# Placing the 512-column operands of an eight-core encoder kernel at multiples of 512 bytes

## The chip, the cores and the metric

The kernel runs on all 8 cores of one Trainium2 chip. Each core runs the same program on its own data, and no core waits for another. The time is device microseconds of the slowest core; lower is better.

## The reference

Two layers over 512 tokens of width 1024, in float32. Each layer is FFN, attention, FFN, and a gated per-layer input:

```python
h = h + 0.5 * swiglu(rmsnorm(h), w_ffn_in[i, 0], w_ffn_out[i, 0])     # 1024 -> 2 x 2816 -> 1024
h = h + diff_attention(rmsnorm(h), ...)          # layer 0: 8 heads, every token sees every token
h = h + neighbourhood_attention(rmsnorm(h), ...) # layer 1: a window of the 8 x 64 token grid
h = h + 0.5 * swiglu(rmsnorm(h), w_ffn_in[i, 1], w_ffn_out[i, 1])
h = h + sigmoid(rmsnorm(h) @ w_ple_gate[i] + b) * (p[i] @ w_ple_proj[i])
```

## The kernel before

Each core makes 64 of the 512 tokens of the output. To do so it needs more tokens in the early stages than in the late ones, so the program has three widths.

**All 512 tokens (FULL).** The first FFN of layer 0 (`ffn_in_pe`, `ffn_out_pe` with `f == 0`) and the keys and values of the first attention work on all 512 tokens. Activations stand with features in the partitions and tokens along the columns. Each is split into two float32r parts, high and low: `x_hi`, `x_lo` (8 tiles of 512 columns) for the normed input, `act_hi`, `act_lo` (22 tiles) for the hidden activation. Each weight chunk (128 partitions x up to 1024 columns, 8 blocks of 128) is loaded into `w_raw`, ScalarE makes `w_hi` from it (line 494), and VectorE or GpSimd makes `w_lo` (line 499). A block of weights is the stationary operand, a tile of the activation the moving one (the streamed one), and three products make one block:

```python
538         def block_high(pe, bank, n, b, x, first):
539             hi = w_buf[PLACE[n][0]][1][:, b * P:(b + 1) * P]
540             pe.matmul(ps[:, bank, :], hi, x[0], start=first, stop=False)
541             pe.matmul(ps[:, bank, :], hi, x[1], start=False, stop=False)
...
545             return pe.matmul(ps[:, bank, :], lo, x[0], start=False, stop=last)
```

There are 592 such blocks, so 1776 matmuls of 512 columns: 352 blocks in the input product of the FFN, 176 in its output product, and 64 for the keys. In the values of the first attention (`values_pe`, lines 1123 to 1125) the roles are exchanged: a 128-column piece of `x_hi` or `x_lo` is stationary, and `w_hi` or `w_lo` is streamed, with 512 columns (96 matmuls) or 256 (192 matmuls). The scores (`scores_a_pe`, line 1292) stream `k_hi` and `k_lo`, 64 partitions x 512 columns, 96 matmuls.

**A window of 184 tokens (WIN).** From the output of the first attention on, the other FFN of layer 0 and the first of layer 1 work on 184 tokens. High and low parts lie side by side in one row of 368 columns (`xw`, `xw_g`, `act_w`), and a block is two matmuls: `w_hi` against all 368 (line 533), then `w_lo` against the first 184 (line 534). There are 1056 such pairs.

**64 tokens (own).** The last FFN, the projection and the gate take unsplit float32 weights as the streamed operand (line 1798, 512 columns), and 64 tokens as the stationary one.

**Order of the work.** Each engine's instructions are written out by hand, with semaphores between them. The sync engine's queue issues the weight loads in the order of the chunks, each as soon as its place is free. The places are triples of 3 x 4096 bytes per partition (`w_raw`, `w_hi`, `w_lo`): four of them, 0 to 3, before the middle of the program, eight from the windowed FFNs on (triples 4 to 7 take the memory of `h`, `x_hi`, `x_lo`).

**Placement.** All tensors in SBUF are placed by hand. `place` puts a tensor at a cursor and moves the cursor on by its row, rounded up to 32 bytes; `triple(i, cur)` places three rows of 4096 bytes:

```python
228         def place(name, shape, dt, at=None):
229             cur = cursor if at is None else at
230             t = nc.alloc_sbuf_tensor_at(name, shape, dt, offset=cur[0])
231             cur[0] += -(-int(np.prod(shape[1:])) * 4 // 32) * 32
...
269         extra = [cursor[0]]
270         h = place("h", (P, DT, S), F32)
271         x_hi = place("x_hi", (P, DT, S), F32R)
272         x_lo = place("x_lo", (P, DT, S), F32R)
273         for i in range(RING, RING_WIN):
274             triple(i, extra)
275         assert extra[0] == cursor[0]
276         shared = cursor[0]
```

The first triple begins at byte 16512 of a partition, that is 32 x 512 + 128, and every row and every 128-column block of a triple is a multiple of 512 bytes long. Before line 269 the cursor has come to 78272 = 152 x 512 + 448. Everything behind it (`h`, `x_hi`, `x_lo`, triples 4 to 7, then at `shared` the activations `act_hi`, `act_lo`, `act_w`, `xw` and the tensors of attention and of the last stages, which lie over one another) takes its start from there.

Of the kernel before, what the change touches and what calls it, by code (L numbers as in the profile page):

```python
# [219 lines left out]
def trunk(nc, ins, out):  # L220
    base = (nc.sbuf_base + 31) // 32 * 32
    with ExitStack() as ctx:
# [3 lines left out]
        cursor = [base]  # L226

        def place(name, shape, dt, at=None):
            cur = cursor if at is None else at
            t = nc.alloc_sbuf_tensor_at(name, shape, dt, offset=cur[0])  # L230
            cur[0] += -(-int(np.prod(shape[1:])) * 4 // 32) * 32
            return t
# [33 lines left out]
        sum_sq = place("sum_sq", (P, S), F32)  # L266
        square = [place(f"square{i}", (P, S), F32) for i in range(2)]
        side = [place(f"side{i}", (P, W), F32) for i in range(N_SIDE)]
        extra = [cursor[0]]
        h = place("h", (P, DT, S), F32)  # L270
        x_hi = place("x_hi", (P, DT, S), F32R)
# [7 lines left out]
        c = [shared]  # L279
# [12 lines left out]
        c = [shared]  # L292
        v_a = place("v_a", (P, 4, D), F32, c)
        o_a = place("o_a", (P, DT, W), F32, c)
        c = [shared + max(c[0] - shared, FT * W2 * 4 + (DT * W + DT * W2) * 4)]
        qk_a = [place(f"qk_a{i}", (P, KQ), F32, c) for i in range(2)]
        sq_a = [place(f"sq_a{i}", (P, KQ), F32, c) for i in range(2)]
        y2_a = place("y2_a", (P, KQ), F32, c)
        k_hi = place("k_hi", (P, S), F32R, c)
        k_lo = place("k_lo", (P, S), F32R, c)  # L300
        q_hi = place("q_hi", (P, W), F32R, c)
# [7 lines left out]
        c = [shared + (4 * D + DT * W2) * 4]  # L309
# [4 lines left out]
        c = [shared]  # L314
# [2007 lines left out]
```

How the kernel before makes its waits and increments, by code:

```python
        def split_wait(eng, n):  # L466
            eng.wait_ge(lo_dve if n in BY_DVE else lo_pool, LO_COUNT[n])
# [13 lines left out]
        def split_hi(act, upto):  # L482
            while Ahead.hi <= min(upto, N_SPLIT - 1):
                n = Ahead.hi
                Ahead.hi += 1
                if CHUNKS[n][1]:
                    continue
                i, size = PLACE[n][0], CHUNKS[n][0] * P
                act.wait_ge(w_in[PLACE[n]], 16 * TURN[n])
                if HI_BEFORE[n] is not None:
                    act.wait_ge(chunk_done, HI_BEFORE[n] + 1)
                act.copy(w_buf[i][1][:, 0:size], w_buf[i][0][:, 0:size]).then_inc(hi_ready, 1)
# [1 line left out]
        def low(eng, n, done):  # L496
            i, size = PLACE[n][0], CHUNKS[n][0] * P
            eng.wait_ge(hi_ready, HI_COUNT[n])
            eng.tensor_tensor(w_buf[i][2][:, 0:size], w_buf[i][0][:, 0:size],
                              w_buf[i][1][:, 0:size].bitcast(F32), ALU.subtract
                              ).then_inc(done, 1)
# [19 lines left out]
        def weights_wait(pe, n):  # L521
            if CHUNKS[n][1]:
                pe.wait_ge(w_in[PLACE[n]], 16 * TURN[n])
            else:
                split_wait(pe, n)
# [21 lines left out]
        def side_copy(act, key, src):  # L547
            i = SIDE[key]
            if i >= N_SIDE:
                act.wait_ge(side_used, i - N_SIDE + 1)
            width = int(np.prod(src.shape[1:]))
            dst = side[i % N_SIDE][:, 0:width]
            if len(src.shape) == 3:
```

## Time and profile before

| what | value |
|---|---|
| time, median of 2 runs | 1056.67 us (1056.23 and 1057.12) |
| the profiled execution's own time | 1056.28 us |
| its span on the slowest core (core 1) | 1054.5 us |
| spans of the 8 cores | 1046.5 to 1054.5 us |
| TensorE matmul busy | 1023.0 us, 97% of the span |
| chain of work that ended last | PE 85%, DMA 7%, DVE 3%, ACT 3% |

The span is the time from the first to the last instruction of a core; 1.8 us of the profiled execution lie outside of it. Matmuls are pipelined: a new one starts before the last has ended, so the mean duration of a matmul (about 390 ns for 512 columns) is not what it costs. Its cost is the time from its start to the start of the next one, which the timeline shows.

### The profile page before, as it was taken

The page shows a single profiled execution, that of the slowest core. Times are in us where ns is not written, and L with a number is a line of the kernel's source. Part 1 is how long each engine was busy: PE and PEld are TensorE (multiplying, and loading weights), DVE is VectorE, ACT ScalarE, POOL GpSimd, SP SyncE. Part 2 cuts the span into 40 slices and gives each one's busy share as a digit, 9 for nine tenths or more (in the row PEclk, how much of TensorE's full clock was granted, in tenths as well). Part 3 has the DMA queues.
Part 4 walks back from the last instruction along what each step waited for, and adds up shares of the span by engine and source line. Part 5 has one row for each costly group of instructions (what it writes and reads, how often), then busy time and mean ns, then how long its engine had stood idle before and what let it go on. Part 6 is the DMA issues. An engine that isn't in the chain of part 4 may idle for free.

```text
span 1054.5 us, 14683 instructions; the slowest of 8 cores (1046.5 to 1054.5 us)
## 1 busy us (share of the span) xinstructions
PE 1023.0 (97%) x5658; PEld 842.8 (80%) x5658; DVE 505.9 (48%) x1025; ACT 476.9 (45%) x903; POOL 178.0 (17%) x89
## 2 busy tenths in 40 slices
PE   7999999999999999999999999999999999999996
PEld 5888888888888888878888999999999988365331
DVE  5522222222111123588847998657899755132001
ACT  5532233322233332577647776547866553144101
POOL 0544444444354434000000000000000000000000
PEclk8999999999999999999999999999999999999999
DMA  7333323322333341333357885685877569999997
GB/s 231 122 100 100 89 91 100 100 83 68 85 103 88 94 135 60 127 104 108 108 165 231 294 258 176 204 255 207 278 245 225 163 223 288 335 331 335 327 325 267
DMA packets 58613, 190.62 MB, mean 181 GB/s; under 512 B 6960, under 2 KB 7856, under 8 KB 58544
## 3 DMA queue, kind: packets, MB, share of 16 engines
q1 hardware_dynamic: 56032, 184.41, 54.9%
q10 hardware_dynamic: 2512, 5.28, 1.8%
q8 instruction: 45, 0.74, 0.3%
q14 instruction: 24, 0.20, 0.1%
HBM read 189.40 MB, written 0.26 MB: 180 GB/s over the span
## 4 chain that ended last, share of the span: by engine, by line
PE 85%; DMA 7%; DVE 3%; ACT 3%; issue 1%; POOL 1%; SPq 0%; ACTq 0%; DVEq 0%
PE ps L533 17%; PE ps L545 13%; PE ps L541 13%; PE ps L540 13%; PE ps L534 7%; DMA w_raw<-in_w 6%; PE ps L1798 5%; PE ps L1550 2%; PE ps L1088 1%; PE ps L930 1%; PE ps L1537 1%; PE ps L1123 1%; PE ps L1125 1%; PE ps L1124 1%; PE ps L1292 1%
## 5 line engine op out<-in xcount | busy, mean ns | idle before, releaser
L494 ACT CAST w_hi<-w_raw 128x1024 fp32r<-128x1024 f32 (+1 forms) x244 | 225.8, 942 | 186.9 <-PE ps L545 174.6
L499 POOL TENSOR_TENSOR w_lo<-w_raw,w_hi 128x1024 fp32r<-128x1024 f32 (+2 forms) x81 | 176.5, 2190 | 252.1 <-ACT w_hi L494 252.0
L499 DVE TENSOR_TENSOR w_lo<-w_raw,w_hi 128x1024 fp32r<-128x1024 f32 (+2 forms) x163 | 174.1, 1088 | 6.9 <-ACT w_hi L494 6.7
L540 PE MATMUL ps<-x_hi,w_hi 128*128 128x512 f32 x416 | 164.4, 395 | 5.9 <-ACT w_hi L494 4.6
L541 PE MATMUL ps<-x_lo,w_hi 128*128 128x512 f32 x416 | 163.8, 394 | 0.0
L545 PE MATMUL ps<-x_hi,w_lo 128*128 128x512 f32 x416 | 162.6, 396 | 0.0
L533 PE MATMUL ps<-act_w,w_hi 128*128 128x368 f32 x352 | 100.4, 362 | 2.6 <-DVE w_lo L499 2.6
L533 PE MATMUL ps<-xw,w_hi 128*128 128x368 f32 x352 | 99.5, 359 | 2.2 <-DVE g_win L830 1.9
L533 PE MATMUL ps<-xw_g,w_hi 128*128 128x368 f32 x352 | 99.2, 358 | 1.5 <-DVE g_win L830 1.3
L540 PEld LDWEIGHTS ps<-x_hi,w_hi 128*128 128x128 f32 x416 | 78.7, 189 | 25.0 <-ACT w_hi L494 4.8
L541 PEld LDWEIGHTS ps<-x_lo,w_hi 128*128 128x128 f32 x416 | 78.7, 189 | 18.0 <-issue 0.2
L545 PEld LDWEIGHTS ps<-x_hi,w_lo 128*128 128x128 f32 x416 | 78.8, 189 | 16.1
L534 PE MATMUL ps<-act_w,w_lo 128*128 128x184 f32 x352 | 87.6, 249 | 0.0
L534 PE MATMUL ps<-xw_g,w_lo 128*128 128x184 f32 x352 | 87.2, 248 | 0.0
L534 PE MATMUL ps<-xw,w_lo 128*128 128x184 f32 x352 | 87.1, 247 | 0.0
L545 PE MATMUL ps<-act_hi,w_lo 128*128 128x512 f32 x176 | 69.3, 394 | 0.0
L533 PEld LDWEIGHTS ps<-act_w,w_hi 128*128 128x128 f32 x352 | 67.0, 190 | 2.8 <-DVE w_lo L499 2.8
L541 PE MATMUL ps<-act_lo,w_hi 128*128 128x512 f32 x176 | 69.0, 392 | 0.0
L533 PEld LDWEIGHTS ps<-xw,w_hi 128*128 128x128 f32 x352 | 66.1, 188 | 2.9 <-issue 2.3
L540 PE MATMUL ps<-act_hi,w_hi 128*128 128x512 f32 x176 | 68.3, 388 | 0.0
L534 PEld LDWEIGHTS ps<-act_w,w_lo 128*128 128x128 f32 x352 | 68.2, 194 | 0.0
L533 PEld LDWEIGHTS ps<-xw_g,w_hi 128*128 128x128 f32 x352 | 66.1, 188 | 1.9 <-issue 1.5
(224 smaller groups left out, 1507.7 us busy)
## 6 DMA issues: line engine op xcount, KB each, us to landing
w_raw<-in_w SPq DMA_DIRECT2D x261, 512.0 KB, 6.2
w_raw<-in_w SPq DMA_DIRECT2D x48, 384.0 KB, 3.9
w_raw<-in_w SPq DMA_DIRECT2D x48, 320.0 KB, 3.5
w_spare<-in_w SPq DMA_DIRECT2D x21, 512.0 KB, 18.5
bias_a<-in_bias_a ACTq DMA_DIRECT2D x16, 192.0 KB, 2.7
h<-in_x ACTq DMA_DIRECT2D x4, 512.0 KB, 9.1
bias_b<-in_bias_b SPq DMA_DIRECT2D x1, 736.0 KB, 6.0
gate_row<-in_gate_row SPq DMA_DIRECT2D x2, 128.0 KB, 6.6
```

The lines of the kernel that those rows point to most:

```text
L494: act.copy(w_buf[i][1][:, 0:size], w_buf[i][0][:, 0:size]).then_inc(hi_ready, 1)
L499: eng.tensor_tensor(w_buf[i][2][:, 0:size], w_buf[i][0][:, 0:size], w_buf[i][1][:, 0:size].bitcast(F32), ALU.subtract).then_inc(done, 1)
L533: pe.matmul(ps[:, bank, 0:W2], hi, x[:, 0:W2], start=first, stop=False)
L534: return pe.matmul(ps[:, bank, 0:W], lo, x[:, 0:W], start=False, stop=last)
L540: pe.matmul(ps[:, bank, :], hi, x[0], start=first, stop=False)
L541: pe.matmul(ps[:, bank, :], hi, x[1], start=False, stop=False)
L545: return pe.matmul(ps[:, bank, :], lo, x[0], start=False, stop=last)
L930: return pe.matmul(ps[:, bank, 0:W], raw_of(n)[:, b * P:(b + 1) * P], x, start=first, stop=last)
L1088: mm = pe.matmul(ps[:, 1, 0:W], raw_of(n)[:, k * P:(k + 1) * P], xw_a[:, k, :], start=k == 0, stop=k == DT - 1)
L1123: pe.matmul(dst, a, hi[:, cols], start=k == 0, stop=False)
L1550: pe.matmul(ps[:, first, :], x_f[:, k, 0:P], w, start=k == 0, stop=k == DT - 1)
L1798: mm = pe.matmul(ps[half * O:(half + 1) * O, bank, 0:width], x, raw_of(n)[:, a:a + width], start=first, stop=last)
```

## The change

Two lines are added. Each rounds a cursor up to the next multiple of 512.

```diff
@@ -266,6 +266,7 @@
         sum_sq = place("sum_sq", (P, S), F32)
         square = [place(f"square{i}", (P, S), F32) for i in range(2)]
         side = [place(f"side{i}", (P, W), F32) for i in range(N_SIDE)]
+        cursor[0] = -(-cursor[0] // 512) * 512
         extra = [cursor[0]]
         h = place("h", (P, DT, S), F32)
         x_hi = place("x_hi", (P, DT, S), F32R)
@@ -296,6 +297,7 @@
         qk_a = [place(f"qk_a{i}", (P, KQ), F32, c) for i in range(2)]
         sq_a = [place(f"sq_a{i}", (P, KQ), F32, c) for i in range(2)]
         y2_a = place("y2_a", (P, KQ), F32, c)
+        c[0] = -(-c[0] // 512) * 512
         k_hi = place("k_hi", (P, S), F32R, c)
         k_lo = place("k_lo", (P, S), F32R, c)
         q_hi = place("q_hi", (P, W), F32R, c)
```

No instruction is added, removed or moved on any engine, and no wait; only addresses differ. The first line moves everything behind it by 64 bytes, the second moves `k_hi`, `k_lo` and the tensors of the first attention placed behind them by 96 in all. Starts, as the remainder of the address by 512:

| tensor | before | after |
|---|---|---|
| triples 0 to 3 (`w_raw`, `w_hi`, `w_lo`) | 128 | 128 |
| `h`, `x_hi`, `x_lo`, `act_hi`, `act_lo`, triples 4 to 7 | 448 | 0 |
| `k_hi`, `k_lo` | 416 | 0 |
| `q_hi`, `q_lo` | 416, 128 | 0, 224 |
| `xw`, `xw_g`, `act_w` (rows of 1472 bytes, so their tiles go through all eight multiples of 64) | 320, 256, 448 | 384, 320, 0 |
| `w_spare` 0 to 4; 5 and 6 | 448; 320 | 0; 384 |

## Rows read from the trace of the kernel before

**Rows 1.** The page: busy time and instructions of each engine, and the chain by line.
```profile
PE 1023.0 (97%) x5658; PEld 842.8 (80%) x5658; DVE 505.9 (48%) x1025; ACT 476.9 (45%) x903; POOL 178.0 (17%) x89
...
PE ps L533 17%; PE ps L545 13%; PE ps L541 13%; PE ps L540 13%; PE ps L534 7%; DMA w_raw<-in_w 6%; PE ps L1798 5%; PE ps L1550 2%; PE ps L1088 1%; PE ps L930 1%; PE ps L1537 1%; PE ps L1123 1%; PE ps L1125 1%; PE ps L1124 1%; PE ps L1292 1%
```

**Rows 2.** Windows: us, busy us and instructions of each engine, granted clock, DMA share, GB/s.
```profile
0.00:10.00 10.00, 5.10 (x28) 4.91 (x28) 0.29 (x3) 2.22 (x3) 0.20 (x4) 1.00 0.72 203
10.00:385.00 375.00, 372.87 (x1612) 304.33 (x1613) 98.52 (x146) 124.03 (x167) 158.75 (x74) 0.99 0.34 102
385.00:546.00 161.00, 157.89 (x932) 132.85 (x931) 103.90 (x225) 91.35 (x186) 17.77 (x7) 1.00 0.35 109
546.00:885.00 339.00, 332.43 (x2328) 330.79 (x2326) 269.86 (x536) 217.72 (x435) 0.72 (x3) 0.99 0.73 231
885.00:1010.00 125.00, 119.12 (x595) 58.70 (x593) 28.19 (x104) 35.11 (x101) 0.61 (x1) 1.00 1.00 332
1010.00:1055.00 45.00, 35.60 (x171) 11.20 (x170) 5.17 (x13) 6.42 (x14) 0.00 (x0) 0.97 0.83 285
```

**Rows 3.** Timeline of PE, FULL stage: start us, us, instruction.
```profile
99.64 0.39 PE L545 MATMUL ps<-x_hi,w_lo 128*128 128x512 f32 x1
99.87 0.39 PE L540 MATMUL ps<-x_hi,w_hi 128*128 128x512 f32 x1
...
165.79 0.39 PE L540 MATMUL ps<-x_hi,w_hi 128*128 128x512 f32 x1
```

**Rows 4.** Timeline of the weight loads, FULL stage.
```profile
99.87 0.19 PEld L541 LDWEIGHTS ps<-x_lo,w_hi 128*128 128x128 f32 x1
100.10 0.19 PEld L545 LDWEIGHTS ps<-x_hi,w_lo 128*128 128x128 f32 x1
```

**Rows 5.** Timeline of PE, values of the first attention, 512 columns.
```profile
388.20 0.39 PE L1123 MATMUL ps<-w_hi,x_hi 128*128 128x512 f32 x1
...
398.00 0.39 PE L1123 MATMUL ps<-w_hi,x_hi 128*128 128x512 f32 x1
```

**Rows 6.** The same, 256 columns.
```profile
420.97 0.28 PE L1123 MATMUL ps<-w_hi,x_hi 128*128 128x256 f32 x1
421.31 0.28 PE L1123 MATMUL ps<-w_hi,x_hi 128*128 128x256 f32 x1
```

**Rows 7.** Timeline of PE, WIN stage: first, some inner and last rows of lines 533 and 534.
```profile
555.51 0.46 PE L533 MATMUL ps<-xw,w_hi 128*128 128x368 f32 x1
...
619.95 0.36 PE L533 MATMUL ps<-xw,w_hi 128*128 128x368 f32 x1
620.14 0.25 PE L534 MATMUL ps<-xw,w_lo 128*128 128x184 f32 x1
620.23 0.36 PE L533 MATMUL ps<-xw,w_hi 128*128 128x368 f32 x1
...
621.35 0.36 PE L533 MATMUL ps<-xw,w_hi 128*128 128x368 f32 x1
...
886.29 0.24 PE L534 MATMUL ps<-act_w,w_lo 128*128 128x184 f32 x1
```

**Rows 8.** Timeline of PE, scores: two row groups at once, 64 x 512 columns.
```profile
446.22 0.39 PE L1292 MATMUL ps<-k_lo,q_hi 64*92 64x512 f32 x2
446.45 0.39 PE L1292 MATMUL ps<-k_hi,q_lo 64*92 64x512 f32 x2
```

**Rows 9.** Groups by line and shape: count, busy us and mean ns of one, idle before, releasers.
```profile
L494 ACT CAST w_hi<-w_raw 128x1024 fp32r<-128x1024 f32 x148 | 154.9, 1050 | 140.4 <-PE ps L545 132.6 <-DMA w_raw<-in_w 7.8
L1798 PE MATMUL ps<-w_raw,x_o 128*64 128x512 f32 x196 | 44.7, 598 | 2.3 <-DVE x_o L1822 1.4 <-DMA w_raw<-in_w 0.8
```

**Rows 10.** Waits over the span: us in total, times, longest.
```profile
POOL w_lo L499 <- ACT w_hi L494: 252.0, 60, 34.0
ACT w_hi L494 <- PE ps L545: 174.6, 55, 4.2
```

## The prediction

> **What bounds the kernel now.** I read the page first. TensorE's matmuls are busy for 97% of the span, and the chain that ended last runs through them for most of its length: lines 533, 545, 541, 540 and 534 alone hold 57% [rows 1]. Then the windows. From 10 to 385 us (the FULL FFN and the first keys) PE is busy 372.87 of 375 us, the granted clock is 0.99 of the 2.4 GHz level, and the DMA engines are at 0.34 of their time; from 546 to 885 us (WIN) PE is busy 332.43 of 339; from 885 us to 1010 the DMA share is 1.00 at 332 GB/s, so the last stage is held by the weight stream as much as by PE [rows 2]. In the first stage the other engines wait for PE and not the reverse: ScalarE's casts wait 174.6 us for the matmuls of line 545, and GpSimd 252.0 us for those casts [rows 10]. So a nanosecond taken from each 512-column matmul before 546 us comes off the span, and one taken from ScalarE, VectorE or a DMA there does not.
>
> **What a streamed matmul costs, and whether addresses matter to it.** The change alters only addresses, so the question is what in the trace depends on them. Cost is read from start to start.
>
> FULL: from the start of line 545 at 99.64 us to that of line 540 at 165.79 us lie 289 matmuls: 66.15 / 289 = 0.2289 us [rows 3]. At 2.4 GHz, 512 columns are 213.3 ns, so there are 15.6 ns beside the columns, in each of 1776 matmuls: 27.7 us. Under each matmul runs the load of the next weights, begun when it begins (both start at 99.87 us) [rows 3, 4].
>
> The values are the same kind of matmul, same columns, same weight load, but with the operands exchanged: the streamed `w_hi` starts at 128 after a multiple of 512, the stationary `x_hi` at 448. There 42 matmuls take 398.00 - 388.20 = 9.80 us, 233.3 ns each [rows 5]: 4.4 ns more than FULL. With 256 columns, three take 0.34 us, 113 ns each [rows 6].
>
> WIN: a pair (lines 533 and 534, 552 columns) takes 280 ns (five pairs from 619.95 to 621.35 us are 1.40 us), and its streamed tiles go through all eight multiples of 64 while its weights lie at 128 or 448. I took the start times of all of lines 533 and 534 (first at 555.51 us, last at 886.29, 1056 pairs, of which 1032 without a gap count) [rows 7], and sorted the pairs by the distance from the stationary to the streamed address, modulo 256:
>
> | distance modulo 256 | pairs | mean ns of a pair |
> |---|---|---|
> | 0 | 266 | 277.6 |
> | 64 | 260 | 282.9 |
> | 128 | 249 | 277.9 |
> | 192 | 257 | 281.3 |
>
> The absolute address does not do it (a streamed tile at 0 against weights at 128 takes 277.5 ns, against weights at 448 it takes 284.2), the distance does, and the same table comes out on each of the 8 cores within 0.4 ns. So the read of the streamed operand and the read of the weights below it get in each other's way, more at odd multiples of 64 than at even ones. All FULL blocks have distance 448 - 128 = 320, which is 64 modulo 256: the dearest class. The values have 192. After the change both have an even one: 0 - 128 is 128 modulo 256, and 128 - 0 is 128.
>
> In the Trainium skill, the page "TensorE: Matmul & The Clock Gate" (Part 2, on LDWEIGHTS) says that loading the next tile's weights does not steal SBUF read bandwidth from the running matmul, and its formula for the gap, N / 2.4 + 2.5, would give 215.8 ns; by that rule addresses could not matter. The rows disagree, 228.9 ns for FULL and 5 ns between classes, and the measurement decides.
>
> **The change, part by part.**
>
> *FULL, 1776 matmuls, from class 64 to class 128.* The trace has no 512-column matmul in class 128, so the price is bounded. The stretch of a WIN pair that looks like FULL is a 368-column stream with one weight load under it (line 533 to line 534): 196.9 ns in class 64 and 194.2 in class 128, 2.7 ns less. The whole pair has two loads and two streams: 282.9 - 277.9 = 5.0 ns less. The second stream is shorter than its weight load (256 columns with a load take 113 ns [rows 6], 184 take 84 from start to start), so part of what the pair shows may be charged to one stream. A further caution: in WIN neighbouring pairs have different classes, and a late start of one can be an early end of the other. I take 3.8 ns, between 2.7 and 5.0: 1776 x 3.8 = 6.7 us less. The ends are 4.8 and 8.9 us less. The far bounds, since a steady class was never seen: all 15.6 ns beyond the columns gone, 27.7 us less; or the 233.3 ns that the values show, 1776 x 4.4 = 7.8 us more.
>
> *Values, 96 matmuls of 512 columns, class 192 to 128.* 281.3 - 277.9 = 3.4 ns each: 0.3 us less. The 192 with 256 columns are held by the weight load; I count nothing, and between 0.3 us less and more.
>
> *Scores, 96 matmuls as 48 concurrent pairs.* A pair of halves takes 230 ns [rows 8] and lies inside attention's chain of ScalarE and VectorE steps. Even 15 ns each way is 0.7 us; I count nothing.
>
> *WIN, 1056 pairs.* Streamed rows of 1472 bytes still pass through all eight offsets, and weights at 128 or 0 in place of 128 or 448 do not alter the mix: each class keeps a quarter of the pairs, 280 ns on average. Nothing, within 0.5 ns x 1056 = 0.5 us.
>
> *The last stage.* The two passes of an unsplit matmul (line 1798, 196 records with `x_o`) [rows 9] lie 423 ns apart from those of the next whether the streamed weights lie at 128 (57 cases) or 448 (39), so float32 streams do not feel the address; the DMA share of 1.00 would hide it anyway [rows 2]. Nothing.
>
> *Casts and transfers.* The cast to `w_hi` takes 1050 ns on average in the 106 cases at 128 and in the 42 at 448 [rows 9]. The weight transfers show no difference by the place where they land. Nothing.
>
> What a faster first stage sets off: the weights are asked for earlier, at a DMA share of 0.34, so they are there; the DMA-bound stretch at the end starts when its places come free, which moves forward with PE, and keeps its length. The gain is not given back. Against the profiled execution: 1056.28 - 6.7 - 0.3 = 1049.3 us; it lies 0.4 us under the median of the runs shown, so by the median 1056.67 - 7.0 = 1049.7 us.
>
> **The rivals.**
>
> *A. Nearly all of the extra time goes.* If the 15.6 ns are one conflict between the two reads and the new distance avoids it in a steady run, a matmul costs little more than its columns. If 13 of the 15.6 ns go, 1776 x 13 = 23.1 us less: 1033.6 us. For it: a constant class was seen only in two bad ones. Against it: in WIN the best class still costs 277.6 ns for 552 columns (230 ns), and alternation takes only 5 ns off.
>
> *B. The position of the streamed operand sets the cost, and an even one is the dear one.* The values stream from 128, an even multiple of 64, and take 233.3 ns; FULL streams from 448, an odd one, and takes 228.9. After the change FULL streams from 0. If that decides, 1776 matmuls take 4.4 ns more: 7.8 us, 1064.5 us, slower than before. Its place is the FULL stage, and it decides as soon as the position costs over 3.8 ns more than the distance saves. For it: it is the only direct comparison of 512-column streams. Against it: WIN's table has no effect of the position alone.
>
> *C. Nothing changes.* The classes in WIN may be only a shift of starts between neighbours: five pairs are 1.40 us whatever the offsets of the tiles inside. Then a steady stream always pays 15.6 ns, and the time is 1056.7 us. For it: the regular sum. Against it: FULL and values differ by 4.4 ns in steady streams whose only differences are role and address. The page "SBUF — State Buffer" of the Trainium skill (the box on cachelines) speaks of lines of 16 bytes, and both 448 and 0 begin one; by that rule the result would be this rival's, and no row here shows it alone.
>
> **How the numbers follow.** The forecast, 3 to 12 us less, gets 0.55; A and what lies between it and the forecast 0.15; B 0.12; C, within 2 us, 0.18. The time is the forecast's, 1049.7 us. The range should leave out 2 in 10: its upper end takes C and half of B, 1060; its lower end takes the far half of the forecast and a part of the way to A, 1037. Faster by over 2% (about what a measurement of this kernel can tell from no change) means under 1035.5 us, so only A reaches it: 0.09. Slower by over 2% would need over 1077.8 us, 12 ns more for every FULL matmul, beyond any row: 0.01. Within 2%: 0.90.
>
> **What would show it.** In the trace of the changed kernel the start-to-start time of lines 540, 541 and 545 should be about 225 ns in place of 228.9, and the stage from 10 to 385 us should end about 6 us earlier, keys included; lines 1123 to 1125 with 512 columns should fall from 233.3 to about 230 ns; the pairs of lines 533 and 534 should stay at 280 ns, and the last DMA-bound stretch should keep its length. The forecast is wrong if lines 540 to 545 stay at 228.9 ns (C), rise towards 233 (B) or fall to 216 (A), or if time comes or goes in WIN.

## The result, and the profile after

The changed kernel is slower: 1063.17 us median of 11 runs against 1057.3 us of the kernel before (10 runs beside it), ratio 1.006, 95% interval 1.0046 to 1.0075. That is 4.9 to 7.9 us more; 7 us less had been forecast. (In some executions a part of the cores ran stretches at a lower granted clock and took longer: ratios leave these executions out, and start-to-start times are read where the granted clock was 1.00.)

The page of the kernel after has the same shape as the one before [rows 1]. The line numbers are 2 higher.

```profile
span 1061.0 us, 14683 instructions; the slowest of 8 cores (1054.7 to 1061.0 us)
## 1 busy us (share of the span) xinstructions
PE 1031.3 (97%) x5658; PEld 843.1 (79%) x5658; DVE 505.7 (48%) x1025; ACT 476.7 (45%) x903; POOL 177.3 (17%) x89
...
L542 PE MATMUL ps<-x_hi,w_hi 128*128 128x512 f32 x416 | 166.9, 401 | 4.5 <-ACT w_hi L496 3.6
L543 PE MATMUL ps<-x_lo,w_hi 128*128 128x512 f32 x416 | 165.2, 397 | 0.0
L547 PE MATMUL ps<-x_hi,w_lo 128*128 128x512 f32 x416 | 163.0, 397 | 0.0
```

PE is busy 8.3 us longer (1031.3 against 1023.0), and the other engines as long as before. The timeline of PE in the kernel after, on its slowest core (core 2), FULL stage, gives the cost of one matmul from start to start:

```profile
99.69 0.39 PE L542 MATMUL ps<-x_hi,w_hi 128*128 128x512 f32 x1
99.92 0.40 PE L543 MATMUL ps<-x_lo,w_hi 128*128 128x512 f32 x1
...
169.69 0.39 PE L542 MATMUL ps<-x_hi,w_hi 128*128 128x512 f32 x1
```

300 matmuls in 70.00 us are 233.3 ns each, 4.4 ns more than before [rows 3]. Half of the cores pay less: on cores 1, 3, 4 and 7 the mean over the whole FULL stage is 232.4 ns, 3.5 more than before, as here on core 3 (300 in 69.72 us):

```profile
99.88 0.40 PE L542 MATMUL ps<-x_hi,w_hi 128*128 128x512 f32 x1
...
169.60 0.39 PE L542 MATMUL ps<-x_hi,w_hi 128*128 128x512 f32 x1
```

Back on the slowest core, the timeline where the values are made, with 512 columns (39 matmuls in 9.10 us, 233.3 ns: unchanged [rows 5]) and with 256 (6 in 0.72 us, about 120 ns; the mean of all of them is 119.3, 5.8 more than before, where the mean on the slowest core was 113.5 [rows 6]), and a pair in WIN (60 in 16.80 us, 280 ns: unchanged [rows 7]):

```profile
394.94 0.39 PE L1125 MATMUL ps<-w_hi,x_hi 128*128 128x512 f32 x1
...
404.04 0.40 PE L1125 MATMUL ps<-w_hi,x_hi 128*128 128x512 f32 x1
...
427.44 0.28 PE L1125 MATMUL ps<-w_hi,x_hi 128*128 128x256 f32 x1
...
428.16 0.28 PE L1125 MATMUL ps<-w_hi,x_hi 128*128 128x256 f32 x1
...
600.03 0.36 PE L535 MATMUL ps<-xw,w_hi 128*128 128x368 f32 x1
...
616.83 0.36 PE L535 MATMUL ps<-xw,w_hi 128*128 128x368 f32 x1
```

Where the time comes from is seen best by the first matmul of each stage. In the kernel after:

```profile
262.09 0.39 PE L542 MATMUL ps<-act_hi,w_hi 128*128 128x512 f32 x1
...
391.75 0.32 PE L1090 MATMUL ps<-xw_a,w_raw 128*128 128x184 f32 x1
...
564.30 0.46 PE L535 MATMUL ps<-xw,w_hi 128*128 128x368 f32 x1
...
740.78 0.46 PE L535 MATMUL ps<-xw_g,w_hi 128*128 128x368 f32 x1
...
894.72 0.59 PE L1552 MATMUL ps<-w_raw,x_f 128*128 128x512 f32 x1
```

In the kernel before:

```profile
257.80 0.39 PE L540 MATMUL ps<-act_hi,w_hi 128*128 128x512 f32 x1
...
385.01 0.47 PE L1088 MATMUL ps<-xw_a,w_raw 128*128 128x184 f32 x2
...
731.88 0.46 PE L533 MATMUL ps<-xw_g,w_hi 128*128 128x368 f32 x1
...
889.33 0.59 PE L1550 MATMUL ps<-w_raw,x_f 128*128 128x512 f32 x1
```

The stretches grow by 4.3 us up to the first product of `act_hi`, by 2.5 us up to the first attention (129.7 against 127.2), and by 2.1 us through it (172.55 against 170.50, the start of WIN before being in rows 7). That is 8.8 us. The matmuls' own account is 1056 x 4.4 ns = 4.6 us in the first stretch, 552 x 4.4 = 2.4 in the second, and in the third, where 56 of the 64 key blocks and the values lie, 168 x 4.4 and 192 x 5.8 ns, 1.9 together: 8.9 us. WIN and what is behind it give some back on the slowest core: its last part up to the raw products took 157.5 us before and 153.9 after. On the other cores that part took 153 to 154.4 us before, so this is one core's waits in one execution and no gain of the change. The middle of the 8 spans rose by 7.4 us, from 1050.0 to 1057.4; after the change the four cores with 232.4 ns span 1054.7 to 1055.5 us, the other four 1059.3 to 1061.0.

### The profile page after: what moved, and what is told of

It is laid out like the page before. It is cut to its first block, busy times and chain, and to the rows that moved or that the text cites. A ratio compares the mean times of both kernels' runs of the same rounds, so it can differ in the third digit from the quotient of the medians.

```text
span 1061.0 us, 14683 instructions; the slowest of 8 cores (1054.7 to 1061.0 us)
## 1 busy us (share of the span) xinstructions
PE 1031.3 (97%) x5658; PEld 843.1 (79%) x5658; DVE 505.7 (48%) x1025; ACT 476.7 (45%) x903; POOL 177.3 (17%) x89
## 4 chain that ended last, share of the span: by engine, by line
PE 86%; DMA 7%; DVE 3%; ACT 3%; issue 1%; SPq 0%; ACTq 0%; DVEq 0%
PE ps L535 17%; PE ps L547 13%; PE ps L542 13%; PE ps L543 13%; PE ps L536 7%; DMA w_raw<-in_w 6%; PE ps L1800 5%; PE ps L1090 2%; PE ps L1552 2%; PE ps L1125 1%; PE ps L1127 1%; PE ps L1126 1%; PE ps L932 1%; PE ps L1539 1%; PE ps L1294 1%
## 5 line engine op out<-in xcount | busy, mean ns | idle before, releaser
L542 PE MATMUL ps<-x_hi,w_hi 128*128 128x512 f32 x416 | 166.9, 401 | 4.5 <-ACT w_hi L496 3.6
L536 PEld LDWEIGHTS ps<-xw,w_lo 128*128 128x128 f32 x352 | 67.3, 191 | 0.0
L536 PEld LDWEIGHTS ps<-xw_g,w_lo 128*128 128x128 f32 x352 | 67.3, 191 | 0.0
```

Of the source, the lines that this page charges most:

```text
L536: return pe.matmul(ps[:, bank, 0:W], lo, x[:, 0:W], start=False, stop=last)
```

## The experiments

All kernels compute the whole result; only placement differs. Distance is (streamed address - stationary address) modulo 256, as in the prediction.

**Which of the two lines.**

```diff
+        cursor[0] += 64          # e1: before `extra`; the second line is left out
+        c[0] = -(-c[0] // 512) * 512   # e2: before k_hi; the first line is left out
```

> The first added line alone: x_hi, x_lo, act_hi, act_lo start at 0 modulo 512 against weights at 128, and k_hi stays off (480). If the first line carries the loss (both theories): the FULL matmuls take 233.3 ns from start to start as in the changed kernel, and the time is 6 us above the kernel before, ratio 1.006. If the keys' line carried it: 228.9 ns and ratio 1.000.

> The second added line alone: k_hi and k_lo at 0 modulo 512, all else as before. Expected by both theories: FULL stays at 228.9 ns, the 96 score matmuls keep their total of 12.5 us within 0.2 us, ratio 1.000. If the keys mattered, up to 0.7 us.

Measured: with the first line alone, FULL takes 233.2 ns on three cores and 232.4 on five, the two values of the changed kernel; with the second alone 228.9 to 229.0. The score matmuls are busy for 13.0 us in both, as before. There is no ratio for either, so what is shown is the cost of the matmuls: their loss is the first line's.

**Position or distance.** Two kernels that keep one of the two and change the other.

```diff
     base = (nc.sbuf_base + 31) // 32 * 32
+    base += 64                   # e3: weights at 192, activations at 0
+        cursor[0] += 384         # e4: weights at 128, activations at 320
```

> Everything from the first weight triple on moves up by 64 bytes: the streamed tiles start at 0 modulo 512 as in the changed kernel, but the weights at 192, so the distance is 64 modulo 256 as before. Theory P (the position of the streamed operand sets the cost, an even multiple of 64 is dear): FULL takes 233.3 ns, ratio 1.006; the values stream from 192 and fall from 233.3 to 228.9 ns. Theory D (the distance sets it): FULL stays at 228.9 ns, values at 233.3 ns, 256-column values at 113.5 ns, ratio 1.000.

> The activations start at 320 modulo 512, weights at 128: the position is an odd multiple of 64 as before, the distance is 192 modulo 256. Theory P: FULL 228.9 ns, ratio 1.000. Theory D with a cost that is the same for either role: FULL 233.4 ns as the values had at distance 192, ratio about 1.007; the values, now at distance 64, fall to 228.9 ns.

The timeline of PE with everything moved by 64 (e3, core 1):

```profile
99.65 0.39 PE L541 MATMUL ps<-x_hi,w_hi 128*128 128x512 f32 x1
...
168.32 0.39 PE L541 MATMUL ps<-x_hi,w_hi 128*128 128x512 f32 x1
```

and with the activations at 320 (e4, core 3), FULL and then the values:

```profile
99.58 0.40 PE L541 MATMUL ps<-x_hi,w_hi 128*128 128x512 f32 x1
...
169.58 0.40 PE L541 MATMUL ps<-x_hi,w_hi 128*128 128x512 f32 x1
...
395.52 0.39 PE L1124 MATMUL ps<-w_hi,x_hi 128*128 128x512 f32 x1
...
405.13 0.39 PE L1124 MATMUL ps<-w_hi,x_hi 128*128 128x512 f32 x1
```

In e3, 300 matmuls take 68.67 us, 228.9 ns, although the streamed tiles lie at 0 as in the changed kernel. In e4, 300 take 70.00 us, 233.3 ns, although the position is an odd multiple of 64 as before; and the values, now at distance 64, take 9.61 / 42 = 228.8 ns. Theory D foretold the 512-column times with their numbers, and theory P none of them. So rival B of the prediction had the right price for the wrong reason: the 4.4 ns come from the distance, not from the position of the streamed operand. What remained wrong in my own theory was which distance is cheap.

**The curve over the distance.** One edit, `cursor[0] += n`, with n = 192, 256, 480 and 32. These four kernels were profiled and have no ratio.

> Activations at 128 modulo 512, weights at 128: distance 0. Theory D1 (only a distance of 64 is cheap, modulo 256): FULL and the 512-column values both take 233 ns. Theory D2 (the WIN table holds in a steady run for distance 0, its cheapest class): below 228.9 ns.

> Activations at 192, weights at 128: distance 64 modulo 512, where the kernel before has 320. Does the distance count modulo 256? D1: yes, FULL 228.9 ns and values 233.4 ns. If it counts modulo 512: another value, above all 233 ns.

> Activations at 416, weights at 128: distance 288, which is 32 modulo 256. Half of a 64-byte step. D1 taken literally: 233 ns. If the cost is a curve over the distance with its low point between 0 and 128: a value between those of distance 0 and 64.

> Activations at 480, weights at 128: distance 352, which is 96 modulo 256. D1 taken literally: 233 ns. If the cost is a curve over the distance: between 228.9 (at 64) and 233.3 ns (at 128), so about 231 ns. The 256-column values, at distance 160 from the other side, between 113.5 (at 192) and 119.4 ns (at 128).

All start-to-start times, from these four, from the kernels before and after and from e1 to e4 (ns, mean of a core over the stage; two values where the cores differ; values of 512 columns in the second column, of 256 in the third):

| distance | FULL | values 512 | values 256 |
|---|---|---|---|
| 0 | 226.8 | 227.1 | 119.9 |
| 32 | 233.3 | none | none |
| 64 | 228.9 | 228.9 | 115.8 to 117.8 |
| 96 | 233.4 | none | none |
| 128 | 232.4 or 233.3 | 232.4 or 233.3 | 118.6 to 119.3 |
| 160 | none | 234.2 | 118.0 to 118.7 |
| 192 | 233.3 | 233.3 | 113.5 to 117.8 |
| 224 | none | 233.3 | 118.3 |

Distance 64 modulo 512 costs what 320 did, so the period is 256 at most. Distance 0 is the cheapest, D2 was right there; it is no smooth curve, since 32 lies between two cheap points and costs 233.3. Streams of 256 columns have an order of their own: their cheapest distance, 192 (113.5 ns on most cores), is a dear one for 512 columns, and distance 0 is their dearest.

**Does WIN have steady classes?** The prediction read its gain from the WIN table, in which neighbouring pairs have different distances. Here the rows of `xw`, `xw_g` and `act_w` are padded to 1536 bytes, a multiple of 256, so each operand keeps one distance (activations at 128 as in e5).

```diff
+WR = W2 + 16
-        xw = place("xw", (P, DT, W2), F32R, c)
+        c[0] += 64                                   # e11 alone
+        xw = place("xw", (P, DT, WR), F32R, c)
-        xw_g = place("xw_g", (P, DT, W2), F32R, [c[0]])
+        c[0] += (shared + 192 - c[0]) % 256          # e10: shared - c[0]
+        xw_g = place("xw_g", (P, DT, WR), F32R, [c[0]])
```

(`act_w` in the same way, and what is placed by their size.)

> As the kernel of distance 0, and the rows of xw, xw_g and act_w padded from 1472 to 1536 bytes, so that every WIN pair has distance 0 too. If the WIN table's cheapest class holds in a steady run: 277.6 ns a pair in place of 280, 2.5 us less, ratio 0.995. If the table shows only a shift between neighbours: 280 ns, ratio 0.997 as without the padding. If steady distance 0 is dearer, as 256 columns are (120 against 113.5 ns): over 280 ns, up to 286, and ratio 1.002.

> Rows padded as before, but each of the three WIN operands keeps one distance of its own: act_w 0, xw 64, xw_g 192. The pairs then show the steady cost of three classes in one trace. By the WIN table: 277.6, 282.9, 281.2 ns. By the 256-column values, which are held by the weight load (120 ns at 0, 113.5 at 192): act_w dearest and xw_g cheapest.

The timeline of PE with three distances, 0 for `act_w`, 64 for `xw`, 192 for `xw_g` (e11, core 1):

```profile
600.13 0.35 PE L537 MATMUL ps<-xw,w_hi 128*128 128x368 f32 x1
...
616.93 0.35 PE L537 MATMUL ps<-xw,w_hi 128*128 128x368 f32 x1
...
680.21 0.35 PE L537 MATMUL ps<-act_w,w_hi 128*128 128x368 f32 x1
...
691.41 0.35 PE L537 MATMUL ps<-act_w,w_hi 128*128 128x368 f32 x1
...
750.25 0.35 PE L537 MATMUL ps<-xw_g,w_hi 128*128 128x368 f32 x1
...
767.05 0.35 PE L537 MATMUL ps<-xw_g,w_hi 128*128 128x368 f32 x1
```

60 pairs in 16.80 us, 40 in 11.20, 60 in 16.80: 280.0 ns each on this core. At distances 0 and 192 that holds on all 8 cores, and the pairs of e10, all at distance 0, take 280.0 on all 8 too; its ratio is 0.9988 (0.9967 to 1.0008). At distance 64 it does not hold everywhere. On core 3 of the same execution, at the granted clock 1.00, the pairs take 278 and 288 ns in turn:

```profile
600.18 0.35 PE L537 MATMUL ps<-xw,w_hi 128*128 128x368 f32 x1
...
617.18 0.35 PE L537 MATMUL ps<-xw,w_hi 128*128 128x368 f32 x1
```

60 pairs in 17.00 us are 283.3 ns. Core 3 does so from the first pair on, cores 0 and 6 from a stop of PE between 573 and 580 us to the end of the stage, and core 5 only between its stops near 564 and 575 us. Cores 1, 2, 4 and 7 take 280.0 but for a few pairs. So the low price of distance 0 in the prediction's table (277.6) and the raised one of 192 (281.3) were starts moved from one pair to the next and vanish in a steady run; the high price of 64 (282.9) comes back on three cores. No steady level lies under 280.0 ns. Distance 128, the one the forecast used, was not held constant in WIN.

**Which weights the stream meets.** As e5, with `w_lo` of triples 0 to 3 moved on by 64 bytes (and a gap of 192 behind it):

```diff
+            at[0] += 64           # before w_raw{i}_2
+            cursor[0] += 64       # before w_lo{i}, and 192 behind it; triples 0 to 3
```

> As the kernel of distance 0, but w_lo of triples 0 to 3 lies 64 bytes further: distance 0 for the two matmuls of w_hi, 192 for the one of w_lo. If the streamed read meets the load of the NEXT weights, the second matmul of a block (x_lo, under which w_lo is loaded) is the one that gets longer; if its own weights count, the third (x_hi with w_lo). In both cases the mean goes up from 226.8 by a third of 6.5 ns, to about 229.0 ns; if it stays at 226.8 or goes to 233, the distance is not a matter of single matmuls.

The timeline of PE (e12, core 0):

```profile
60.50 0.39 PE L547 MATMUL ps<-x_hi,w_hi 128*128 128x512 f32 x1
60.73 0.39 PE L548 MATMUL ps<-x_lo,w_hi 128*128 128x512 f32 x1
60.96 0.40 PE L552 MATMUL ps<-x_hi,w_lo 128*128 128x512 f32 x1
61.20 0.39 PE L547 MATMUL ps<-x_hi,w_hi 128*128 128x512 f32 x1
...
99.33 0.39 PE L547 MATMUL ps<-x_hi,w_hi 128*128 128x512 f32 x1
...
168.66 0.39 PE L547 MATMUL ps<-x_hi,w_hi 128*128 128x512 f32 x1
```

The mean is 69.33 / 300 = 231.1 ns, 2.1 more than the 229.0 expected; the three of a block take 228.4, 229.2 and 235.6 ns. The long one is the third, with `w_lo` as its own weights and `w_hi` being loaded under it, as the theory of the own weights said. But the first two rose as well, by 1.6 and 2.4 ns, which neither expectation had. I count this as inconclusive: the distance acts on single matmuls, but a matmul's cost also depends on its neighbours.

**The change completed, and timed runs on one chip.** e13 is the changed kernel with the weights at a multiple of 512 too:

```diff
-    base = (nc.sbuf_base + 31) // 32 * 32
+    base = -(-nc.sbuf_base // 512) * 512
```

> The changed kernel with the weights' base rounded up to 512 as well, so that both operands of a FULL matmul start at multiples of 512: distance 0, all positions other than in the kernel of distance 0 before. If only the distance counts: 226.8 ns for FULL and for the 512-column values, 119.9 for 256 columns, ratio 0.997. If the absolute position has a part: another value.

> The changed kernel itself, beside the one before and the one with the weights rounded too, on one chip. FULL 233.3 ns, ratio 1.006 as measured first; against the kernel with the weights rounded too, 1776 x 6.4 = 11.4 us more, about 1.1%.

In e13 the values took 227.1 and 119.9 ns, as at distance 0 in e5, and the stretch from the first product of `act_hi` to the first attention took 126.0 us on all 8 cores; it takes 126.0 in e5, 127.2 before and 129.1 or 129.7 after, also on all 8. So at distance 0 the absolute position has no part. FULL in e14 takes 232.4 ns on seven cores and 233.2 on one. The ratios, 0.9991 (0.996 to 1.0022) for e13 and 0.9994 (0.9912 to 1.0076) for e14, have intervals that hold both the expected value and 1, so they decide nothing. The kernel of distance 0, timed twice, and the changed kernel once more beside the second:

> The kernel of distance 0 (activations at 128 modulo 512, weights at 128), timed. Its trace showed 226.8 ns for a FULL matmul, 2.1 ns under the kernel before: 1776 x 2.1 = 3.7 us less, and the 192 values of 256 columns 6.3 ns each more, at most 1.2 us. Expected ratio 0.997, between 0.9965 and 0.998. If the start-to-start time did not carry to the whole: 1.000.

> The kernel of distance 0 timed once more, since the first interval (0.9948 to 1.0006) leaves open whether it beats the kernel before. 1776 x 2.1 ns less and up to 1.2 us back in the 256-column values: 2.5 to 3.7 us, ratio 0.9965 to 0.998. If the whole does not follow the first stage: 1.000.

> The changed kernel beside it on the same chip: 1776 x 4.4 ns = 7.8 us more than before in the first stages, ratio between 1.005 and 1.0075, and about 11 us over the kernel of distance 0.

| kernel | ratio to before | 95% interval |
|---|---|---|
| distance 0, first time (e9) | 0.9977 | 0.9948 to 1.0006 |
| distance 0, second time (e15) | 0.9976 | 0.9956 to 0.9996 |
| changed kernel beside it (e16) | 1.0064 | 1.0046 to 1.0082 |

The timeline of PE at distance 0 (e15, slowest core), FULL and then the values of 256 columns:

```profile
99.55 0.39 PE L541 MATMUL ps<-x_hi,w_hi 128*128 128x512 f32 x1
...
167.55 0.39 PE L541 MATMUL ps<-x_hi,w_hi 128*128 128x512 f32 x1
...
417.30 0.28 PE L1124 MATMUL ps<-w_hi,x_hi 128*128 128x256 f32 x1
...
417.66 0.28 PE L1124 MATMUL ps<-w_hi,x_hi 128*128 128x256 f32 x1
```

300 in 68.00 us, 226.7 ns, and 120 ns. Adding 192 bytes in place of 64 before `h` beats both kernels: by 0.24% the one before (1052.38 us at the lowest, against 1054.94), a margin that only the second interval keeps clear of 1, and by 0.9% the changed one.

## Why the prediction was wrong, point by point

- **What bounds the kernel: right.** The time of a 512-column matmul went into the span nearly one for one (8.8 us of growth up to WIN, 8.9 by the matmuls' account), and no other engine was busy for longer.
- **Addresses matter, by the distance of the two operands: right.** e3 and e4 show it. The prediction weighed a rule of the Trainium skill against it ("TensorE: Matmul & The Clock Gate", Part 2: loading the next tile's weights takes no SBUF read bandwidth from the running matmul), read as leaving addresses no part. That reading does not hold for these streams: 226.7 to 233.3 ns for the same instruction at other addresses.
- **FULL, "from class 64 to class 128", 3.8 ns less: this is the step that failed.** The trace had no steady 512-column matmul at distance 128, and I took its price from the WIN table, by which 128 is cheap. It is dear: 232.4 ns on four cores of the changed kernel and 233.3 on the other four, its slowest among them, 3.5 or 4.4 more. The table was no source for that price. It sorted pairs whose neighbours had other distances, and e11 and e10 show that its low value for distance 0 and its raised one for 192 were shifts of start times: at a constant distance a pair takes 280.0 ns, or 283.3 at distance 64 on three cores. Nor does a pair follow the 512-column streams: distance 0 takes 2.1 ns off a FULL matmul and nothing off a pair. For distance 128 itself no steady pair was measured, so how its 277.9 came about stays open. The warning stood in the text (a late start of one can be an early end of the other; five pairs are 1.40 us whatever the offsets), as rival C's ground, but the term was sized as if it did not hold.
- **The far bound, 7.8 us more, taken from the values:** met on the slowest core, 4.4 ns for each of 1776; 3.5 ns, or 6.2 us, on half of the cores. The values had 233.3 at distance 192, not 128, so that the two prices agree is in part luck.
- **Values of 512 columns, 0.3 us less:** 0 to 0.1, since distances 192 and 128 cost nearly the same. **Values of 256 columns, nothing, as held by the weight load:** wrong, they follow the distance too; from 113.5 to 119.3 ns on the slowest cores before and after, 1.1 us more.
- **Scores, WIN, last stage, casts and transfers, nothing:** right within what shows; the scores stay at 13.0 us and WIN pairs at 280 ns.
- **The rivals.** B gave 1064.5 us and it came to 1063.2; its place and price were right, its mechanism (position) fell with e3. A fell: at the best distance 13.4 ns beside the columns stay. C fell: a steady stream does not always pay 15.6 ns.
- **The range** was cut at 1060, in the middle of B, though B's price was the only one taken from a steady 512-column stream.

Open: why 128 and 192 are dear and 0 and 64 cheap, what sets the level on each core where there are two, and what e12's first two matmuls pay for. The order for 256 columns was only observed.

## What to carry to other kernels

Rounding only the streamed operand to a multiple of 512 was no gain here but a loss of 0.6%; what counted was its distance from the stationary operand. So place both by one rule and measure two or three distances, which costs one added number. A difference between neighbours in a mixed sequence says nothing on a steady one until a stretch with one value alone has been timed: sum over a whole period first, and if the sum does not move, the difference may be only a shift. Read that stretch on every core, since one core alone would have shown 280.0 ns where three of eight take 283.3. And where the trace has one steady case of the very instruction, its price goes ahead of a finer one from another shape.

## What the runs showed of the hardware that was not expected

**One program has more than one steady cost.** At the same addresses and the granted clock 1.00, cores can differ: at distance 128 a FULL matmul takes 232.4 or 233.3 ns (four cores each after the change, seven and one in e14), a WIN pair at distance 64 takes 280.0 or 283.3 (e11), and a 256-column value at distance 192 takes 113.5 on most cores and 115.4 to 117.8 on the others. In e11 the long stretches at either level begin behind a stop of PE or with the stage and then last until the next stop (279 pairs on core 0, 318 on core 3), so the level may be set by how a stream starts; that was not tested.

**Several costs lie on a grid, not all.** With 6.67 ns as the unit (16 columns at 2.4 GHz, or 64 bytes of float32 in a partition), a FULL matmul takes 34 units at distance 0 (226.7 ns), 34 1/3 at 64 (228.9), 35 at 32, 96 and 192 (233.3), and 34 2/3 on average in e12 (231.1); a WIN pair takes 42 (280.0) or 42 1/2 (283.3). The 232.4 ns at distance 128 and the 234.2 at 160 do not fit. 512 columns alone are 32. That the unit is a step in the read of the operands is an inference, not shown.
